# Mean of a layer norm in one VectorE operation instead of two, in an eight-core hybrid decoder layer on Trainium2

## Chip, cores and metric

The kernel runs on the 8 cores of one Trainium2 chip as one program. Each core computes its own 1,024 prompt positions (after a halo of 2,048 earlier ones) and 16 rows of the sample part. The metric is the device time of one execution in microseconds, which is that of the slowest core. Medians over several executions are compared.

## What is computed

One decoder layer: a root-mean-square norm, one input projection, dilated attention on half of the columns and a chunked spatial gate on the other half, gates, an output projection with a residual add, and a last norm. The part that the change touches is the layer norm of `vc`, 1,024 columns of the input projection, after a GELU:

```python
def _layer_norm(x, g, b):
    xf = x.astype(jnp.float32)
    mu = jnp.mean(xf, axis=-1, keepdims=True)
    var = jnp.mean(jnp.square(xf - mu), axis=-1, keepdims=True)
    y = (xf - mu) * lax.rsqrt(var + EPS)
    return (y * g + b).astype(x.dtype)
...
vc = _layer_norm(jax.nn.gelu(vc), ln_g, ln_b)
...
mixed = jnp.einsum('gts,bcsgk->bctgk', _masked_spatial(w_s), vr) + jnp.transpose(b_s)[:, :, None]
return u * mixed.reshape(B, S, D_CHUNK)
```

The normed rows (`vr` is `vc` in chunks of 128 positions) go into a masked 128x128 position-mixing product for each of 8 channel groups. The product, plus its bias, is multiplied with `gelu(u)`.

## The kernel before

Everything is written by hand for five engine queues. A list of events made by `order_p` gives the order of the work up to attention, and each engine's program walks that list and picks out its own events. Engines are coupled by semaphores alone.

The input projection runs as tiles of 16 accumulating matmuls (lines 789 and 791), first the keys and values, then `vc`, then `u` (piece 6, 7) and the queries (piece 8, 9). The `vc` part has nine blocks of rows, called positions `pos` 0 to 8 here: pos 0 is the block of the 16 sample rows, pos 1 to 8 are the eight prompt blocks of 128 rows. Each block has two tiles of 512 columns (event `E` with piece 4, then piece 5). Tiles go through four PSUM banks in turn.

For one block the layer norm is this chain:

- ScalarE, line 1025: GELU of each half, PSUM to SBUF (`vcg`), each with a row sum as its accumulator output into a column of the small statistics tile `sm` (columns `c0` and `c0 + 1`). ScalarE does the second half of a block only after the square root of the block before it, and both functions load a table.
- VectorE, lines 1256 and 1258: sum of the two columns, then times 1/1024. Line 1265: subtraction of the mean (`vcc`, 128x1024). Line 1272: square with row sum. Line 1275: variance plus epsilon.
- ScalarE, line 1039: square root. VectorE, lines 1281 and 1284: reciprocal, then the scaling by it and by `ln_g` (`vco`).
- GpSimd, line 1476 (line 1470 for pos 0): plus `ln_b`, 128x1024, two inputs in SBUF, result in `vcn`.
- TensorE, lines 832 and 834 (event `M`): the mixing product of the block, 8 matmuls. VectorE, lines 1295 and 1297: plus bias, PSUM to SBUF.

Order around these steps: on VectorE the mixing bias of block pos - 3 comes behind line 1275 of block pos, and then the reciprocal of block pos. On TensorE the mixing product of block pos - 3 comes behind the tiles of block pos; the products of blocks 6, 7 and 8 come behind the first, second and fourth tile of `u`. A mixing product waits for the bias of the product two before it (`s_mixd`), since the two share a half of PSUM. On GpSimd, between line 1476 of block 7 and that of block 8, stand two weight loads (line 1439, piece 8 and piece 7, 2,048 KB each in SBUF), whose descriptors GpSimd writes. Piece 8 (queries) is first used by the tenth tile of `u` and queries, counted from the first tile of `u`.

`s_vst` counts the small steps of the chain: four for each block before. ScalarE waits on it at line 1024 (the buffer `vcg` is free when line 1265 has read it) and at line 1038.

Of the kernel before, what the change touches and what calls it, by code (L numbers as in the profile page):

```python
# [8 lines left out]
ALU = mybir.AluOpType  # L9
# [334 lines left out]
def build_program():  # L344
# [43 lines left out]
    with ExitStack() as es:  # L388
# [3 lines left out]
        def sem(name):  # L392
            return es.enter_context(nc.semaphore(name))
# [7 lines left out]
        sm = A.f32(64)  # L401
# [136 lines left out]
        s_vst = sem("vc_stat_step")  # L538
# [67 lines left out]
        def xt_quad(g, q):  # L606

            n = 4 * GROUPS[g][1]
            return xst[:, q, 0:n].rearrange("p (j t) -> p j t", j=4)
# [345 lines left out]
        def scalar_program(E):  # L955
# [3 lines left out]
            for ev in ORDERP:  # L959
                if ev[0] == 'F':  # L960
                    g, q = ev[1], ev[2]
                    t0, nt = GROUPS[g]
                    x = xt_quad(g, q)
                    E.wait_ge(s_xin[q], 16 * (g + 1))
                    if g < NHALO:
                        if g == 0 and q == 0:
                            E.wait_ge(s_gin, 16)
                        if g >= 2 and q == 0:
                            E.wait_ge(s_nat, LAST_OF_G[g - 2] + 1)
                        for jj in range(4):  # L970
                            j = 4 * q + jj
                            E.activation(out=xnT[:, j, t0:t0 + nt], in_=x[:, jj, :], func=AF.Copy, scale=gcol[:, j:j + 1]).then_inc(s_xg, 1)  # L972
                        E.wait_ge(s_xg, 16 * g + 4 * q + 4)
                    else:
                        E.wait_ge(s_acc, adds_of_squares(g, q - 1) if q else adds_of_squares(g - 1, 3))
                    E.activation(out=squares(g, q), in_=x, func=AF.Square).then_inc(s_sq, 1)  # L976
                elif ev[0] == 'S':
                    g = ev[1]
                    n = sum(STAT_OPS[:g])
                    E.wait_ge(s_ms, n + STAT_OPS[g])  # L980
                    if g < NHALO:
                        E.activation(out=sm[:, 24:28], in_=sm[:, 20:24], func=AF.Sqrt).then_inc(s_sd, 1)
                    else:
                        w = width(g, 2)
                        E.activation(out=sm[:, 24:26], in_=sm[:, 20:22], func=AF.Sqrt).then_inc(s_sd, 1)
                        E.activation(out=sm[0:w, 26:27], in_=sm[0:w, 22:23], func=AF.Sqrt).then_inc(s_sd, 1)
                elif ev[0] == 'E':
                    k = ev[1]
                    p, n, t0, nt, g = TILES[k]
                    cc = 512 * (p % 2)  # L990
                    if k in ROPE_OF:
                        continue
                    E.wait_ge(s_nat, k + 1)
                    if p < 4:
                        if k in VSCR_OF:
                            v = VSCR_OF[k]
                            if v == 0:
                                E.wait_ge(s_v1, 2)
                            if v >= 2:
                                E.wait_ge(s_vs[v % 2], 16 * (v // 2))  # L1000
                            to = vbf[v % 2][:, :, 0:3:2, :]
                            z = nbank(k).rearrange("p (h e c) -> p h e c", h=4, e=2)
                            if g < NHALO:
                                E.wait_ge(s_rs, g + 1)
                                E.activation(out=to, in_=z, func=AF.Copy, scale=sm[:, n:n + 1]).then_inc(s_vbf, 1)  # L1005
                            else:
                                E.activation(out=to, in_=z, func=AF.Copy).then_inc(s_vbf, 1)
                        else:
                            E.activation(out=Vs[0:16, cc:cc + 512], in_=nbank(k)[0:16, :], func=AF.Copy).then_inc(s_vsd2, 1)
                        if k in OWN_OF:  # L1010
                            o = OWN_OF[k]
                            if o >= 3:
                                E.wait_ge(s_of[o % 3], 16 * (o // 3))
                            E.activation(out=of[o % 3][0:nt, :], in_=nbank(k)[0:nt, :], func=AF.Copy).then_inc(s_vf, 1)  # L1014
                            E.wait_ge(s_vf, OWNV.index(k) + 1)
                            dst = v_own[t0:t0 + 128, cc:cc + 512] if n < 24 else v_samp[:, cc:cc + 512]
                            E.dma_start(out=dst, in_=of[o % 3][0:nt, :]).then_inc(s_of[o % 3], 16)
                    elif p < 6:
                        pos, hh = CBLK.index(n), p - 4
                        c0 = 48 + 8 * (pos % 2)  # L1020
                        if pos == 0 and hh == 0:
                            E.wait_ge(s_xo, 48)
                        if pos >= 2 and hh == 0:
                            E.wait_ge(s_vst, 4 * (pos - 2) + 3)
                        E.activation(out=vcg[pos % 2][0:nt, hh * 512:(hh + 1) * 512], in_=nbank(k)[0:nt, :], func=AF.Gelu_apprx_tanh,
                                     accum_out=sm[0:nt, c0 + hh:c0 + hh + 1]).then_inc(s_gel, 1)
                    else:
                        q = MUL_OF[k]
                        if q == 0:
                            E.wait_ge(s_xfree, 1)  # L1030
                        if q >= 5:
                            E.wait_ge(s_tm, q - 4)
                        E.activation(out=sil[q % 5][:, 0:nt], in_=nbank(k)[:, 0:nt], func=AF.Gelu_apprx_tanh).then_inc(s_gel, 1)
                elif ev[0] == 'R':
                    pos = ev[1]
                    nt = own_rows((pos - 1) % 9)
                    c0 = 48 + 8 * (pos % 2)
                    E.wait_ge(s_vst, 4 * pos + 4)
                    E.activation(out=sm[0:nt, c0 + 6:c0 + 7], in_=sm[0:nt, c0 + 5:c0 + 6], func=AF.Sqrt).then_inc(s_vsd, 1)
                    if pos == 1:  # L1040
                        E.wait_ge(s_vsf, 1)
                        E.wait_ge(s_nat, LAST_OF_P[3] + 1)
                        E.activation(out=vcn_of(8)[0:16, :], in_=vco[0][0:16, :], func=AF.Copy).then_inc(s_vns, 1)

            for g in range(NFIRST):
                nt = GTILES[g][3]
# [6 lines left out]
            for ev in ORDERA:  # L1053
# [19 lines left out]
                elif ev[0] == 'GE':  # L1073
                    g = ev[1]
                    nt = GTILES[g][3]
# [12 lines left out]
            for b in range(8):  # L1088
                nt = own_rows(b)
# [96 lines left out]
        def vector_program(E):  # L1186
            for ev in ORDERP:
                if ev[0] == 'A':
                    g, q = ev[1], ev[2]
                    nt = GROUPS[g][1]  # L1190
# [13 lines left out]
                elif ev[0] == 'S':  # L1204
# [18 lines left out]
                    for b in range(DIAG_OPS[g]):  # L1223
                        w = width(g, b)
                        E.tensor_scalar(out=part[0:w, 128 * b:128 * b + w], in0=identf[0:w, 0:w], scalar1=sm[0:w, r0 + b:r0 + b + 1], scalar2=None,
                                        op0=ALU.mult).then_inc(s_dg, 1)
                elif ev[0] == 'T':
                    g = ev[1]
                    t0, nt = GROUPS[g]
# [4 lines left out]
                    else:  # L1234
# [3 lines left out]
                        for j in range(16):  # L1238
                            E.scalar_tensor_tensor(out=xnT[:, j, t0:t0 + nt], in0=xt_quad(g, j // 4)[:, j % 4, :], scalar=gcol[:, j:j + 1], in1=ps7[:, 0:nt],
                                                   op0=ALU.mult, op1=ALU.mult).then_inc(s_xo, 1)  # L1240
# [8 lines left out]
                elif ev[0] == 'E' and TILES[ev[1]][0] == 5:  # L1249
                    k = ev[1]  # L1250
                    p, n, t0, nt, g = TILES[k]
                    pos = CBLK.index(n)
                    c0 = 48 + 8 * (pos % 2)
                    g_, c_, o_ = vcg[pos % 2], vcc[pos % 2], vco[pos % 2]
                    E.wait_ge(s_gel, GELU_OF[k] + 1)
                    E.tensor_tensor(out=sm[0:nt, c0 + 2:c0 + 3], in0=sm[0:nt, c0:c0 + 1], in1=sm[0:nt, c0 + 1:c0 + 2], op=ALU.add).then_inc(s_vst, 1)  # L1256
                    E.wait_ge(s_vst, 4 * pos + 1)
                    E.tensor_scalar(out=sm[0:nt, c0 + 3:c0 + 4], in0=sm[0:nt, c0 + 2:c0 + 3], scalar1=1.0 / 1024, scalar2=None, op0=ALU.mult).then_inc(s_vst, 1)
                    E.wait_ge(s_vst, 4 * pos + 2)
                    if pos == 0:  # L1260
                        E.wait_ge(s_kt, adds_until(NKR - 1))
                        E.wait_ge(s_rof, len(OWNK))
                    if pos >= 2:
                        E.wait_ge(s_vco, pos - 1)
                    E.tensor_scalar(out=c_[0:nt, :], in0=g_[0:nt, :], scalar1=sm[0:nt, c0 + 3:c0 + 4], scalar2=None, op0=ALU.subtract).then_inc(s_vst, 1)
                    E.wait_ge(s_vst, 4 * pos + 3)
                    if pos >= 3:
                        E.wait_ge(s_vcn, pos - 2)
                    if pos == 2:
# [6 lines left out]
                elif ev[0] == 'R':  # L1276
                    pos = ev[1]
                    nt = own_rows((pos - 1) % 9)
                    c0 = 48 + 8 * (pos % 2)
# [5 lines left out]
                                           op0=ALU.mult, op1=ALU.mult).then_inc(s_vco, 1)  # L1285
                elif ev[0] == 'M':
                    pos = ev[1]
                    b = (pos - 1) % 9
                    nt = own_rows(b)
# [6 lines left out]
                    else:  # L1296
                        E.tensor_tensor(out=CT[:, :, 1024:1040].rearrange("p g (b t) -> p g b t", b=4), in0=mix_ps(pos).rearrange("p g (b t) -> p g b t", b=4),
                                        in1=bsb[:, :, 0:4].unsqueeze(2).to_broadcast([128, 8, 4, 4]), op=ALU.add).then_inc(s_mixd, 1)
                elif ev[0] == 'D':
                    k = ev[1]  # L1300
                    p, cb, t0, nt, g = TILES[k]
# [75 lines left out]
            for b in range(8):  # L1377
                nt = own_rows(b)
# [5 lines left out]
                if b >= 2:  # L1384
# [8 lines left out]
                                       op0=ALU.mult, op1=ALU.mult).then_inc(s_yn, 1)  # L1393
# [392 lines left out]
```

## Time and profile before

| what | value |
|---|---|
| executions of the kernel before | 1005.74, 1008.74, 1010.25 us (median 1008.74) |
| the profiled execution | 1007.25 us |
| span of its slowest core (core 1), first to last instruction | 1005.7 us |
| spans of the eight cores | 991.8 to 1005.7 us |
| busy share on core 1: TensorE, VectorE, ScalarE, GpSimd | 89%, 58%, 36%, 13% |
| granted TensorE clock, mean over core 1 | 0.959 of full speed |

The profiled execution's own time lies 1.5 us above the span of its slowest core. Busy shares are means over stages with different limits. In the rows further down, a time in square brackets at the end of a row is how long the engine had been idle and what released it.

### The profile page before, as it was taken

Reading aid. Unit: us, or ns where it says so; the run is one execution under the profiler, and the core shown is the slowest. Engines: PE = TensorE matmul, PEld = TensorE weight load, DVE = VectorE, ACT = ScalarE, POOL = GpSimd, SP = SyncE. Lnnn points to the kernel's source line nnn. Section 1 sums busy time; section 2 is a strip of 40 time slices with the busy share of each in tenths; the row PEclk is TensorE's granted clock in tenths of the full one; section 3 lists DMA queues with packets and bytes.
Section 4 is the critical chain, followed back from the end, with each engine's and each line's share of the span. In section 5 each row is a group of like instructions: output and inputs, shape, how many; then the busy total and the mean of one; then the engine's idle time right before and its main releaser. Section 6 shows DMA issues by size and latency. Waiting matters only on the chain.

```text
span 1005.7 us, 17299 instructions; the slowest of 8 cores (991.8 to 1005.7 us)
## 1 busy us (share of the span) xinstructions
PE 898.3 (89%) x5878; PEld 503.5 (50%) x5878; DVE 580.0 (58%) x1050; ACT 365.9 (36%) x568; POOL 135.1 (13%) x167
## 2 busy tenths in 40 slices
PE   0979999999998997899599999889888848899997
PEld 0424444444554553344366666567556636544443
DVE  2297435678789650268737557667656626623334
ACT  6060185422131111454310004656657526611112
POOL 2000000000000000122300111435333322200000
PEclk9979999999998999899799999999989979999999
DMA  9989454414243389800596684999999984815422
GB/s 249 200 206 232 95 165 119 118 38 147 67 165 102 107 156 198 161 3 1 66 213 89 74 122 89 139 185 175 192 171 188 183 181 98 208 52 210 167 99 80
DMA packets 99268, 138.53 MB, mean 138 GB/s; under 512 B 38288, under 2 KB 82448, under 8 KB 94816
## 3 DMA queue, kind: packets, MB, share of 16 engines
q0 software_dynamic: 45056, 55.53, 37.8%
q1 hardware_dynamic: 51328, 77.51, 25.2%
q10 hardware_dynamic: 2800, 4.40, 1.2%
q8 instruction: 50, 0.82, 0.3%
q14 instruction: 34, 0.28, 0.1%
HBM read 166.40 MB, written 26.54 MB: 192 GB/s over the span
## 4 chain that ended last, share of the span: by engine, by line
PE 57%; DMA 15%; DVE 12%; ACT 7%; issue 7%; POOL 1%; DVEq 0%; ACTq 0%; POOLq 0%; SPq 0%
PE ps L789 19%; PE ps L949 12%; PE ps L791 9%; DMA vscr<-arena 6%; PE ps L889 5%; PE ps L773 4%; DMA arena<-vscr 3%; DMA arena<-ckt 3%; DMA k_own<-arena 2%; PE ps L854 2%; PE ps L876 2%; ACT arena L972 2%; DVE arena L1256 1%; DVE arena L1162 1%; DVE arena L1161 1%
## 5 line engine op out<-in xcount | busy, mean ns | idle before, releaser
L791 PE MATMUL ps<-arena 128*128 128x512 bf16 (+1 forms) x1088 | 248.0, 387 | 9.0 <-ACT arena L1014 9.0
L789 PE MATMUL ps<-arena 128*128 128x352 bf16 (+2 forms) x1488 | 251.4, 329 | 1.6 <-DVE arena L1162 1.6
L789 PEld LDWEIGHTS ps<-arena 128*128 128x128 bf16 x1488 | 146.6, 99 | 101.6 <-issue 4.2
L791 PEld LDWEIGHTS ps<-arena 128*128 128x128 bf16 (+1 forms) x1088 | 107.1, 99 | 140.7 <-issue 21.1
L889 PE MATMUL ps<-arena 128*128 128x352 bf16 (+1 forms) x704 | 135.9, 322 | 1.4 <-DVE arena L1371 0.8
L1059 ACT ACTIVATE arena<-ps 128x512 bf16<-128x512 f32 x160 | 95.4, 597 | 90.8 <-PE ps L854 90.2
L949 PE MATMUL ps<-arena 128*128 128x512 bf16 (+1 forms) x576 | 124.6, 379 | 1.9 <-DVE arena L1340 1.9
L1344 DVE TENSOR_TENSOR arena<-arena 128x512 bf16<-128x512 bf16 x120 | 53.4, 449 | 71.0 <-ACT arena L1059 69.8
L949 PEld LDWEIGHTS ps<-arena 128*128 128x128 bf16 (+1 forms) x576 | 55.8, 97 | 70.5 <-issue 2.6
L876 PE MATMUL ps<-arena 128*128 128x128 bf16 (+2 forms) x736 | 64.1, 217 | 27.1 <-DMA arena<-vscr 13.1
L889 PEld LDWEIGHTS ps<-arena 128*128 128x128 bf16 x704 | 68.5, 101 | 35.6 <-issue 4.8
L876 PEld LDWEIGHTS ps<-arena 128*128 128x128 bf16 x736 | 49.1, 101 | 46.2 <-issue 30.3
L773 PE MATMUL ps<-arena 128*128 128x512 bf16 x176 | 44.2, 413 | 29.0 <-ACT arena L972 22.9
L1160 DVE TENSOR_TENSOR arena<-ps,arena 128x512 f32<-128x512 f32 (+2 forms) x80 | 46.6, 583 | 35.4 <-PE ps L789 34.9
L854 PE MATMUL ps<-arena 128*128 128x128 bf16 (+2 forms) x296 | 64.3, 293 | 1.4 <-ACT arena L1059 1.3
L1439 POOL DMA_DIRECT2D arena<-w_in x8 | 9.4, 1174 | 399.4 <-PE ps L789 333.0
L1489 POOL TENSOR_TENSOR arena<-arena 128x512 bf16<-128x512 bf16 x40 | 48.3, 1209 | 105.8 <-ACT arena L1059 105.0
L1194 DVE TENSOR_TENSOR arena<-arena 128x1024 f32<-128x1024 f32 (+2 forms) x28 | 30.1, 1074 | 54.2 <-ACT arena L976 54.2
L976 ACT ACTIVATE arena<-arena 128x2048 f32<-128x2048 f32 (+2 forms) x28 | 46.9, 1674 | 26.1 <-DVE arena L1203 14.7
L1005 ACT ACTIVATE arena<-ps,arena 128x512 bf16<-128x512 f32 x32 | 21.9, 685 | 94.7 <-PE ps L791 64.6
L1093 ACT ACTIVATE arena<-arena 128x2048 f32<-128x2048 f32 x8 | 15.3, 1910 | 91.8 <-DVE arena L1386 91.8
L1161 DVE TENSOR_TENSOR arena<-ps,arena 64x512 f32<-64x512 f32 (+2 forms) x80 | 47.2, 589 | 2.5
(133 smaller groups left out, 871.2 us busy)
## 6 DMA issues: line engine op xcount, KB each, us to landing
arena<-xt_halo SPq DMA_DIRECT2D x16, 1024.0 KB, 10.0
arena<-w_in POOLq DMA_DIRECT2D x8, 2048.0 KB, 32.5
vscr<-arena SPq DMA_DIRECT2D x48, 192.0 KB, 2.4
arena<-w_in POOLq DMA_DIRECT2D x8, 1024.0 KB, 20.5
arena<-ckt POOLq DMA_DIRECT2D x16, 512.0 KB, 14.2
arena<-cvt POOLq DMA_DIRECT2D x16, 512.0 KB, 15.3
arena<-x_own SPq DMA_DIRECT2D x8, 1024.0 KB, 5.4
y_own<-arena SPq DMA_DIRECT2D x8, 1024.0 KB, 4.5
```

The lines of the kernel that those rows point to most:

```text
L773: ins = E.matmul(out=nbank(k), lhsT=Wst[SLOT[p]][:, j, b * 128:b * 128 + 128], rhs=xnT[:, j, t0:t0 + nt], start=(j == 0), stop=(j == 15))
L789: ins = E.matmul(out=nbank(k)[:, 0:nt], lhsT=W[:, j, b * 128:(b + 1) * 128], rhs=xnT[:, j, t0:t0 + nt], start=(j == 0), stop=(j == 15))
L791: ins = E.matmul(out=nbank(k)[0:nt, :], lhsT=xnT[:, j, t0:t0 + nt], rhs=W[:, j, :], start=(j == 0), stop=(j == 15))
L854: ins = E.matmul(out=ps_unit(u)[:, c:c + 2 * nq].rearrange("p (e r i) -> p e r i", e=2, i=qs.shape[3]), lhsT=ks, rhs=qs, start=True, stop= ...
L876: ins = E.matmul(out=to, lhsT=Vt[:, vt, 64 * e:64 * e + 128], rhs=PTf[u % (LAG + 1)][:, pc].rearrange("p (r i) -> p r i", i=to.shape[2]), ...
L889: ins = E.matmul(out=gbank(g), lhsT=WG[w % 3][:, j, cs:cs + 128], rhs=xnT[:, j, t0:t0 + nt], start=(j == 0), stop=(j == 15))
L949: ins = E.matmul(out=po[0:nt, q * 512:(q + 1) * 512], lhsT=lh, rhs=rh, start=(j == 8), stop=(j == 7))
L976: E.activation(out=squares(g, q), in_=x, func=AF.Square).then_inc(s_sq, 1)
L1059: E.activation(out=PTf[u % (LAG + 1)], in_=ps_unit(u), func=AF.Exp, scale=SCALE).then_inc(s_exp, 1)
L1161: E.tensor_tensor(out=b[0:64], in0=z[64:128], in1=tab[64:128, 1], op=ALU.mult).then_inc(s_kz, 1)
L1344: E.tensor_tensor(out=PTf[u % (LAG + 1)], in0=PTf[u % (LAG + 1)], in1=unit_mask(u), op=ALU.mult).then_inc(s_pt, 1)
L1489: E.tensor_tensor(out=PTf[u % (LAG + 1)], in0=PTf[u % (LAG + 1)], in1=unit_mask(u), op=ALU.mult).then_inc(s_ptg, 1)
```

## The change

The sum of the two columns and the scaling become one `tensor_scalar`: the first half's sum is its tensor input, the second half's sum its per-row scalar (add), and 1/1024 the constant of its second step (multiply). So one operation and one semaphore wait fall away for each of nine blocks, and `s_vst` counts three steps for a block instead of four. Nothing else is moved.

```diff
                         if pos >= 2 and hh == 0:
-                            E.wait_ge(s_vst, 4 * (pos - 2) + 3)
+                            E.wait_ge(s_vst, 3 * (pos - 2) + 2)
...
-                    E.wait_ge(s_vst, 4 * pos + 4)
+                    E.wait_ge(s_vst, 3 * pos + 3)
...
                     E.wait_ge(s_gel, GELU_OF[k] + 1)
-                    E.tensor_tensor(out=sm[0:nt, c0 + 2:c0 + 3], in0=sm[0:nt, c0:c0 + 1], in1=sm[0:nt, c0 + 1:c0 + 2], op=ALU.add).then_inc(s_vst, 1)
-                    E.wait_ge(s_vst, 4 * pos + 1)
-                    E.tensor_scalar(out=sm[0:nt, c0 + 3:c0 + 4], in0=sm[0:nt, c0 + 2:c0 + 3], scalar1=1.0 / 1024, scalar2=None, op0=ALU.mult).then_inc(s_vst, 1)
-                    E.wait_ge(s_vst, 4 * pos + 2)
+                    E.tensor_scalar(out=sm[0:nt, c0 + 3:c0 + 4], in0=sm[0:nt, c0:c0 + 1], scalar1=sm[0:nt, c0 + 1:c0 + 2], scalar2=1.0 / 1024, op0=ALU.add, op1=ALU.mult).then_inc(s_vst, 1)
+                    E.wait_ge(s_vst, 3 * pos + 1)
...
-                    E.wait_ge(s_vst, 4 * pos + 3)
+                    E.wait_ge(s_vst, 3 * pos + 2)
```

## Rows read from the trace of the kernel before

**Rows 1.** The page: span, and busy us of TensorE with its share.
```profile
span 1005.7 us, 17299 instructions; the slowest of 8 cores (991.8 to 1005.7 us)
...
PE 898.3 (89%) x5878; PEld 503.5 (50%) x5878; DVE 580.0 (58%) x1050; ACT 365.9 (36%) x568; POOL 135.1 (13%) x167
```

**Rows 2.** Waits of TensorE, 412 to 500 us: in total, times, longest us.
```profile
PE ps L832 <- DVE arena L1295: 11.3, 3, 5.9
```

**Rows 3.** Timeline of TensorE: start us, us, engine line op, tiles, [idle before].
```profile
474.61 0.61 PE L832 MATMUL ps<-arena 128*128 128x128 bf16 x8 [0.98 <-DVE arena L1295]
475.06 2.55 PE L789 MATMUL ps<-arena 128*128 128x352 bf16 x16
483.46 1.01 PE L832 MATMUL ps<-arena 128*128 128x128 bf16 x8 [5.86 <-DVE arena L1295]
...
492.59 1.01 PE L832 MATMUL ps<-arena 128*128 128x128 bf16 x8 [4.43 <-DVE arena L1295]
```

**Rows 4.** Timeline of VectorE, ScalarE and GpSimd through one block, 442 to 451 us.
```profile
442.04 2.35 POOL L1476 TENSOR_TENSOR arena<-arena 128x1024 bf16<-128x1024 f32 x1 [6.39 <-DVE arena L1284]
...
442.27 2.13 DVE L1256 TENSOR_TENSOR arena<-arena 128x1 f32<-128x1 f32 x1 [0.38 <-ACT arena L1025]
...
444.51 0.15 DVE L1258 TENSOR_SCALAR arena<-arena 128x1 f32<-128x1 f32 x1
444.85 0.75 DVE L1265 TENSOR_SCALAR arena<-arena 128x1024 f32<-128x1024 f32 x1 [0.18 <-DVE arena L1258]
445.78 1.22 DVE L1272 SCALAR_TENSOR_TENSOR arena<-arena 128x1024 f32<-128x1024 f32 x1 [0.18 <-DVE arena L1265]
...
447.35 1.28 ACT L1039 ACT_TABLE_LOAD   x1 [4.60 <-DVE arena L1275]
...
448.95 0.16 DVE L1281 RECIPROCAL arena<-arena 128x1 f32<-128x1 f32 x1 [1.30 <-ACT arena L1039]
...
450.71 2.35 POOL L1476 TENSOR_TENSOR arena<-arena 128x1024 bf16<-128x1024 f32 x1 [6.32 <-DVE arena L1284]
...
450.95 2.13 DVE L1256 TENSOR_TENSOR arena<-arena 128x1 f32<-128x1 f32 x1 [0.38 <-ACT arena L1025]
```

**Rows 5.** Timeline of VectorE at block 0, then of GpSimd and VectorE at block 8.
```profile
418.10 0.15 DVE L1256 TENSOR_TENSOR arena<-arena 16x1 f32<-16x1 f32 x1 [44.49 <-ACT arena L1025]
...
487.88 2.47 POOL L1439 DMA_DIRECT2D arena<-w_in  x2
...
488.06 0.15 DVE L1258 TENSOR_SCALAR arena<-arena 128x1 f32<-128x1 f32 x1
488.39 1.20 DVE L1265 TENSOR_SCALAR arena<-arena 128x1024 f32<-128x1024 f32 x1 [0.18 <-DVE arena L1258]
491.22 1.23 DVE L1295 TENSOR_TENSOR arena<-ps,arena 128x1024 bf16<-128x1024 f32 x1
```

**Rows 6.** Attention: a copy's durations (ns min/median/max), and GpSimd's add beside one copy.
```profile
L1114 DVE COPY arena<-arena x32: 407/418/1428, 530.0 to 835.9; 32x1024 bf16<-32x1024 bf16 x32
...
754.67 1.15 POOL L1489 TENSOR_TENSOR arena<-arena 128x512 bf16<-128x512 bf16 x1 [2.35 <-ACT arena L1059]
754.67 1.42 DVE L1114 COPY arena<-arena 32x1024 bf16<-32x1024 bf16 x1
```

**Rows 7.** Windows of core 1: length, busy us of each engine, granted clock, DMA.
```profile
490.00:492.00 2.00, 0.00 (x0) 0.00 (x0) 1.89 (x4) 0.66 (x1) 0.35 (x1) 0.60 0.29 20
492.00:494.00 2.00, 1.41 (x11) 1.18 (x12) 1.33 (x3) 1.97 (x3) 0.00 (x0) 0.50 1.15 171
496.00:498.00 2.00, 2.00 (x11) 1.14 (x10) 0.83 (x1) 0.18 (x1) 1.11 (x1) 0.70 1.05 151
```

**Rows 8.** First load of line 1439 after 487 us: us to landing; TensorE after it.
```profile
DMA to landing us min/median/max: 23.7/23.7/23.7
...
500.39 89.47 PE L789 MATMUL ps<-arena 128*128 128x352 bf16 x608
```

**Rows 9.** Waits of TensorE after 494 us: core 3, core 1, core 6 (total, times, longest).
```profile
PE ps L789 <- DMA arena<-w_in: 1.2, 1, 1.2
...
PE ps L876 <- DMA arena<-vscr: 13.1, 1, 13.1
...
PE ps L876 <- DMA arena<-vscr: 4.7, 1, 4.7
```

## Prediction

> **What bounds the kernel now.** I read the page first: TensorE is busy 89% of the span [rows 1], so a change on VectorE can only matter where TensorE waits for it. The waits of TensorE between 412 and 500 us show such a place: 11.3 us in three waits for line 1295, the bias behind a mixing product [rows 2]. The timeline of TensorE gives them one by one: 0.98 us before the product of block 5, 5.86 us before block 6, 4.43 us before block 7 [rows 3]. Behind the last, TensorE runs 608 matmuls in one row [rows 8]. So what counts is when the product of block 7 may start. It waits for the bias of block 5, which started at 491.22 us behind line 1275 of block 8 [rows 5]: the whole layer norm chain down to block 8.
>
> The timeline through one block [rows 4] shows what the chain turns on. GpSimd's add starts at 442.04 and again at 450.71, a period of 8.67 us. VectorE's sum of two columns, line 1256, is recorded with 2.13 us; the same operation with GpSimd idle took 0.15 us [rows 5]. It starts 0.23 us behind GpSimd's add and ends at 444.40, 0.01 us behind that add's end (442.04 + 2.35 = 444.39). So it is held until GpSimd is through. Then follow line 1258 (0.15 us), line 1265 (start 444.85), 1272, 1275, the table load and square root, 1281, 1284, and the next add. GpSimd's add is thus on the chain. The GELU that feeds line 1256 is not: it is ready 2.1 us before line 1256 ends, and that slack is larger than any gain below.
>
> TensorE does not set the pace: it waits only in the three places, so what the chain gains, TensorE gains at block 7.
>
> **The change, part by part.**
>
> *Removed: line 1258 and its wait, nine times.* Line 1256 ends at 444.40 and line 1265 starts at 444.85, with line 1258 between; from 1258's end (444.66) to 1265's start are 0.19 us [rows 4]. The new operation is also followed directly by 1265, with that same gap. So 0.45 - 0.19 = 0.26 us fall away for each block if the new operation ends where line 1256 ends now.
>
> *Exchanged: two column inputs become one column input and a per-row scalar.* Does GpSimd's add still hold it? No row shows a one-column `tensor_scalar` that meets an add of GpSimd. One bound is that it is held as line 1256 is: 0.26 us a block. The other is that it is not. Then line 1265 gets its turn 0.15 + 0.19 us behind 442.27, at 442.61, while the add still runs, and is itself held. What does it cost to be held there? A copy with one input in SBUF, of 0.418 us by its median, took 1.42 us beside an add that started with it: it ended at 756.09, 0.27 us behind the add's end at 755.82 [rows 6]. Line 1256 (0.15 us) ended 0.01 us behind. In both, what shows behind the add is the operation's own time less about 0.14 us. Line 1265 (0.75 us) would then end 0.61 us behind the add, instead of 1.21 us (445.60 - 444.39), a gain of 0.60 us a block. A gain of nothing is excluded by the removed row; the merged operation itself may cost a little more than 0.15 us with its scalar, but in the held case that is hidden.
>
> I take held. The nearest rows are two. Line 1256 has the same one column and is held. Line 1265 has the new operation's kind, with a per-row scalar too, and took 1.20 us instead of 0.75 beside GpSimd's descriptor writing [rows 5], so one-input operations of this kind also want what GpSimd uses.
>
> The Trainium skill, "SBUF — State Buffer", section "Who interferes with whom", says that VectorE with at most one SBUF input and outside its two-port modes does not contend with GpSimd. By that rule alone the new operation would go free, and the gain would be the larger one. "VectorE: DVE Perf Modes", section "What auto-detection actually checks", lets `tensor_scalar` take the two-port mode when the outermost non-unit dimensions are even or equal in source and result. A single column has no such dimension; read as "equal", it would be held. No row here decides between the readings.
>
> *Ends of the chain, held case.* Block 0 meets no add (0.15 us) and gains the same 0.26 us. Blocks 1 to 7 gain 7 x 0.26 = 1.82. At block 8, line 1265 meets GpSimd's descriptor writing for line 1439: line 1258 at 488.06, 0.18 us behind its start at 487.88, was not held, line 1265 at 488.39 was, by 0.45 us [rows 5]. The new 1265 would come 0.25 us behind that start. If it is held, it ends where it does now and block 8 gains nothing; if it slips in first, it gains 0.26 + 0.45 = 0.71. I take nothing, since the row that was held is of the same operation. Sum at block 7's product: 0.26 + 1.82 = **2.1 us** (2.8 with the other end).
>
> *Behind it.* The load of piece 8 is issued behind GpSimd's add of block 7, so it moves by the same 2.1 us. It landed at 487.88 + 23.7 = 511.6; TensorE needs it five tiles behind 500.39, each 89.47 / 38 = 2.35 us, at 512.2 [rows 8]: 0.6 us to spare. In the held case both move together and the gain passes. The granted clock was 0.60 and 0.50 in the windows of the last wait and 0.70 at 496 to 498 us [rows 7], so the clock fell during the idle time and rose again only with work under way. The mixing product at half speed takes 1.01 against 0.61 us [rows 3]. A wait that is 2 us shorter in two places can shift this by some tenths of a microsecond in either direction; I count nothing.
>
> The sum against the profiled execution: 1007.25 - 2.1 = 1005.2 us. That execution was 1.5 us below the median of the runs shown; against the median, 1008.74 - 2.1 = **1006.6 us**.
>
> **The rivals.**
>
> *Not held.* Block 0 gains 0.26 us. Block 1 to 7 gain 0.60 each, 4.2 us. At block 8 line 1265 would already be waiting when GpSimd's add ends, ahead of the descriptor writing, and gain 0.60 + 0.45 = 1.05. Sum 5.4 us at block 7's product. But the load of piece 8 moves by only 0.26 + 4.2 = 4.4 us, and with 0.6 us to spare TensorE waits for it: the gain ends at some 4.9 us, 1008.74 - 4.9 = 1003.8 us. Core 3 shows such a wait already, 1.2 us [rows 9]. For it: the new operation has one tensor input. Against: the rows on 1265 and the copy.
>
> *Absorbed.* The load of piece 8 lands no earlier than now, because its transfer and not its issue decides (all cores load at about that time). Then TensorE keeps 0.6 us, 1008.1 us. Against it: nothing but its issue holds its start.
>
> *Slower.* Later the slowest core waits 13.1 us for one load of the values from `vscr`, another core 4.7 us [rows 9], so the landing of that load varies by 8 us between cores at the same place. With the arrivals of all cores shifted, core 1's wait may grow. It decides from a growth of 2.1 us on; at the whole spread, 8.4 us, the time would be 1008.74 - 2.1 + 8.4 = 1015.0 us. Against: all cores move by about the same amount, so their relative order stays.
>
> **How the numbers follow.** Held 0.53, not held 0.34, absorbed 0.08, slower 0.05. A measurement of this kernel can tell about 0.5% from no change, 5.0 us: below 1003.7 or above 1013.8 us. The held case stays within it but for the spread of medians (the three runs span 4.5 us), 0.03 of its chance; the not held case, at 1003.8, is cut in half, 0.17; slower by over 0.5% is the upper part of the last rival, 0.03. That gives 0.20 faster, 0.77 same, 0.03 slower. The range takes in the not held case with 2 us below it, 1001.8, and on the other side the absorbed case with some 2 us of spread, 1010.0.
>
> **What would show it.** Held: the merged line lasts about 2.1 us in blocks 3 to 8 and ends with GpSimd's add; line 1265 (now 1263) starts 0.2 us behind it and lasts 0.75; the period is 8.4 us; TensorE's three waits sum to 9.2 us. Not held: the merged line lasts 0.15 us, 1263 some 2.4 us, the period is 8.1 us, the waits sum to about 6 us and a wait for the weights of piece 8 appears at line 789. The prediction is wrong if the period shrinks but the product of block 7 isn't earlier, or if the load of piece 8 lands where it did.

## The result, and the profile after

The changed kernel took 1005.58 us in the median (23 runs) against 1009.54 us of the kernel before (23 runs); the ratio is 0.9955, with a 95% interval of 0.9933 to 0.9976, so 4.5 us less. In some executions the cores of one half of the chip ran at a lower granted clock and took longer; ratios here and below leave these executions out, the medians hold them, and of a profile taken in one only the other four cores are read. The forecast was 1006.6 us in a range of 1001.8 to 1010.0, with the change within 0.5%. The time lay in that range and the change was that small; the mechanism was not the one forecast. What happened on the chain is the rival "not held".

The page of the changed kernel, span and busy times (its profiled execution took 1005.55 us):

```profile
span 1004.0 us, 17281 instructions; the slowest of 8 cores (981.6 to 1004.0 us)
...
PE 897.8 (89%) x5878; PEld 503.1 (50%) x5878; DVE 574.2 (57%) x1041; ACT 366.4 (36%) x568; POOL 135.4 (13%) x167
```

The core that ended last is 1.7 us shorter than before [rows 1], less than the medians say; one execution is not a measurement of this change. The timeline of VectorE, ScalarE and GpSimd through one block of the changed kernel (start us, us, engine, line; in brackets the idle time and its releaser) answers to [rows 4]:

```profile
441.75 2.35 POOL L1474 TENSOR_TENSOR arena<-arena 128x1024 bf16<-128x1024 f32 x1 [5.73 <-DVE arena L1282]
441.99 0.21 DVE L1256 TENSOR_SCALAR arena<-arena 128x1 f32<-128x1 f32 x1 [0.38 <-ACT arena L1025]
442.38 2.27 DVE L1263 TENSOR_SCALAR arena<-arena 128x1024 f32<-128x1024 f32 x1 [0.18 <-DVE arena L1256]
444.83 1.23 DVE L1270 SCALAR_TENSOR_TENSOR arena<-arena 128x1024 f32<-128x1024 f32 x1 [0.18 <-DVE arena L1263]
...
449.77 2.35 POOL L1474 TENSOR_TENSOR arena<-arena 128x1024 bf16<-128x1024 f32 x1 [5.67 <-DVE arena L1282]
450.01 0.22 DVE L1256 TENSOR_SCALAR arena<-arena 128x1 f32<-128x1 f32 x1 [0.38 <-ACT arena L1025]
```

The merged operation starts 0.24 us behind GpSimd's add, as line 1256 did, and is through in 0.21 us while the add runs on. The subtraction (now line 1263) takes its place: 2.27 us recorded for 0.75 us of work. It ends at 444.65, 0.55 us behind the add's end (441.75 + 2.35 = 444.10), where it ended 1.21 us behind before. The add's period is 8.02 us instead of 8.67.

TensorE's waits between 412 and 520 us (in total, times, longest us), and its timeline:

```profile
PE ps L832 <- DVE arena L1293: 5.6, 2, 3.1
PE ps L789 <- DMA arena<-w_in: 4.0, 1, 4.0
```

```profile
475.01 2.55 PE L789 MATMUL ps<-arena 128*128 128x352 bf16 x16
480.08 0.61 PE L832 MATMUL ps<-arena 128*128 128x128 bf16 x8 [2.52 <-DVE arena L1293]
...
487.74 0.66 PE L832 MATMUL ps<-arena 128*128 128x128 bf16 x8 [3.10 <-DVE arena L1293]
...
494.97 11.88 PE L789 MATMUL ps<-arena 128*128 128x352 bf16 x80
510.88 1.41 PE L789 MATMUL ps<-arena 128*128 128x352 bf16 x8 [4.03 <-DMA arena<-w_in]
```

The waits for the bias fell from 11.3 us [rows 2] to 5.6. Counted from the first operation of block 0 (418.10 before, 419.12 after), the product of block 7 started at 74.49 before and at 68.62 after: 5.9 us earlier. On all eight cores it stood at 74.44 to 74.49 before and at 68.59 to 68.63 after. Then the second row of the waits takes a part back: the first tile on piece 8 waits 4.0 us for its weights. Counted in the same way, that tile started at about 94.1 before (512.2, as worked out in the prediction) and at 91.8 after, so this core kept some 2.3 us of its gain. The load's issue on GpSimd, and its way to landing:

```profile
484.13 2.52 POOL L1437 DMA_DIRECT2D arena<-w_in  x2
```

```profile
DMA to landing us min/median/max: 26.5/34.4/42.3
```

It was issued 4.8 us earlier in the same count (487.88 before) and took 26.5 us instead of 23.7 [rows 8]. Over the eight cores the wait was 3.5, 4.0, 1.4, 0, 0, 3.8, 0 and 2.5 us; before, only core 3 waited for this load, 1.2 us [rows 9].

The granted clock did its part too. The windows (length, busy us of each engine, clock, DMA) around and behind the last wait:

```profile
486.00:488.00 2.00, 0.26 (x5) 0.29 (x6) 1.48 (x4) 1.49 (x2) 0.65 (x1) 1.00 0.23 20
488.00:490.00 2.00, 2.00 (x14) 1.20 (x11) 1.74 (x3) 1.75 (x2) 0.08 (x1) 0.54 1.06 139
490.00:492.00 2.00, 2.00 (x11) 1.07 (x10) 1.98 (x2) 0.00 (x0) 2.00 (x1) 0.61 1.01 119
492.00:494.00 2.00, 2.00 (x16) 1.34 (x14) 0.00 (x0) 0.45 (x1) 0.27 (x1) 1.00 1.06 142
```

Before, the clock fell inside the last wait [rows 7], and the product of block 7 took 1.01 us [rows 3]. Here the wait was over first, and the product took 0.66 us. TensorE then worked at the lower of its two levels, 1.2 GHz, from about 488.2 to 491.5 us; before, it did so from 492.6 to about 497.2 (both read in windows of 0.5 us), some 4.6 us instead of 3.3. From the start of that product to the 80 matmuls behind the product of block 8 it took 7.23 us (487.74 to 494.97) instead of 7.80 (492.59 to 500.39), so the clock gave back another 0.6 us.

### The profile page after: what moved, and what is told of

The parts are those of the page before. It is cut to its first block, busy times and chain, and to the rows that moved or that the text cites. A ratio compares the mean times of both kernels' runs of the same rounds, so it can differ in the third digit from the quotient of the medians.

```text
span 1004.0 us, 17281 instructions; the slowest of 8 cores (981.6 to 1004.0 us)
## 1 busy us (share of the span) xinstructions
PE 897.8 (89%) x5878; PEld 503.1 (50%) x5878; DVE 574.2 (57%) x1041; ACT 366.4 (36%) x568; POOL 135.4 (13%) x167
## 4 chain that ended last, share of the span: by engine, by line
PE 60%; DMA 19%; DVE 9%; issue 5%; ACT 5%; POOL 1%; DVEq 0%; ACTq 0%; POOLq 0%; SPq 0%
PE ps L789 18%; PE ps L791 14%; PE ps L949 12%; DMA arena<-w_in 7%; PE ps L889 5%; DMA vscr<-arena 4%; DMA arena<-vscr 3%; DMA arena<-ckt 3%; DMA k_own<-arena 2%; PE ps L854 2%; PE ps L876 2%; PE ps L773 2%; DVE arena L1263 1%; ACT arena L1059 1%; PE ps L761 1%
## 5 line engine op out<-in xcount | busy, mean ns | idle before, releaser
L773 PE MATMUL ps<-arena 128*128 128x512 bf16 x176 | 44.7, 415 | 29.7 <-DMA arena<-w_in 23.7
```

The costliest lines, as they stand in the source:

```text
L773: ins = E.matmul(out=nbank(k), lhsT=Wst[SLOT[p]][:, j, b * 128:b * 128 + 128], rhs=xnT[:, j, t0:t0 + nt], start=(j == 0), stop=(j == 15))
```

## The experiments

The theory after the result: GpSimd's add held the old operation because of its second tensor input. The new one has none and goes free, and the subtraction behind it waits in its place. The rivals: removing an operation and a wait gained by itself; the kind or the size of the operation decides. Second question: is the gain really cut by the load of piece 8? Numbers of lines differ by 2 or 4 in kernels with inserted lines. Each kernel ran beside the kernel before.

**Exchange only.** Both operations stay; the first becomes a `tensor_scalar`.

```diff
-E.tensor_tensor(out=sm[0:nt, c0 + 2:c0 + 3], in0=sm[0:nt, c0:c0 + 1], in1=sm[0:nt, c0 + 1:c0 + 2], op=ALU.add)
+E.tensor_scalar(out=sm[0:nt, c0 + 2:c0 + 3], in0=sm[0:nt, c0:c0 + 1], scalar1=sm[0:nt, c0 + 1:c0 + 2], scalar2=None, op0=ALU.add)
```

> Both operations stay, but the first is a tensor_scalar with the second half's sum as its per-row scalar. Theory (the second tensor input was what GpSimd's add held): the first operation lasts 0.21 us, the second 0.15 us, line 1265 waits for the add and lasts about 1.9 us, and ends where it ends in the changed kernel; the period of a block is 8.0 us, the time that of the changed kernel within 0.2%. Rival (one operation and one wait less was what gained): the period stays 8.67 us and the time that of before.

The timelines of VectorE, then of GpSimd:

```profile
452.13 0.21 DVE L1256 TENSOR_SCALAR arena<-arena 128x1 f32<-128x1 f32 x1 [0.38 <-ACT arena L1025]
452.45 0.15 DVE L1258 TENSOR_SCALAR arena<-arena 128x1 f32<-128x1 f32 x1
452.78 2.01 DVE L1265 TENSOR_SCALAR arena<-arena 128x1024 f32<-128x1024 f32 x1 [0.18 <-DVE arena L1258]
```

```profile
451.89 2.34 POOL L1476 TENSOR_TENSOR arena<-arena 128x1024 bf16<-128x1024 f32 x1 [5.67 <-DVE arena L1284]
459.90 2.35 POOL L1476 TENSOR_TENSOR arena<-arena 128x1024 bf16<-128x1024 f32 x1 [5.67 <-DVE arena L1284]
```

Both short operations run through beside the add, and the period is 8.01 us with the operation still there: the whole gain on the chain comes from the exchange, none from the removal. The 0.33 us of the second operation pass while line 1265 would wait anyway. The ratio, 0.9970 (0.9944 to 0.9996), cannot be told from the changed kernel's.

**Merged, but with two tensor inputs.** One operation, whose second sum is a tensor again. It computes first sum / 1024 plus second sum, so its mean is another number.

```diff
-E.tensor_scalar(out=sm[0:nt, c0 + 3:c0 + 4], in0=sm[0:nt, c0:c0 + 1], scalar1=sm[0:nt, c0 + 1:c0 + 2], scalar2=1.0 / 1024, op0=ALU.add, op1=ALU.mult)
+E.scalar_tensor_tensor(out=sm[0:nt, c0 + 3:c0 + 4], in0=sm[0:nt, c0:c0 + 1], scalar=1.0 / 1024, in1=sm[0:nt, c0 + 1:c0 + 2], op0=ALU.mult, op1=ALU.add)
```

> One operation as in the change, but with both sums as tensor inputs (scalar_tensor_tensor). It computes first sum / 1024 plus second sum, so the mean is not the reference's. Theory (the second tensor input is held): the operation lasts 2.1 us and ends with GpSimd's add, the period is 8.4 us, the gain over before at most 2.1 us. Rival (removal alone gains all): period 8.0 us.

Its line 1256 (ns min/median/max), and GpSimd's timeline:

```profile
L1256 DVE SCALAR_TENSOR_TENSOR arena<-arena x9: 148/2130/2143, 419.8 to 485.4; 128x1 f32<-128x1 f32 x8, 16x1 f32<-16x1 f32 x1
```

```profile
443.13 2.35 POOL L1474 TENSOR_TENSOR arena<-arena 128x1024 bf16<-128x1024 f32 x1 [6.13 <-DVE arena L1282]
451.55 2.35 POOL L1474 TENSOR_TENSOR arena<-arena 128x1024 bf16<-128x1024 f32 x1 [6.06 <-DVE arena L1282]
```

Held again, and the removal alone shortens the period by 0.25 us, to 8.42: the 0.26 us of the forecast's held case. The product of block 7 started 72.35 to 72.43 us behind the first operation of block 0 over the eight cores, 2.1 us earlier than before, as that case's sum had it. The ratio is 0.9981 (0.9952 to 1.0011); 2.1 us would be 0.9979.

**Two columns.** The merged `tensor_scalar` on two columns, of which the first is the mean.

```diff
-E.tensor_scalar(out=sm[0:nt, c0 + 3:c0 + 4], in0=sm[0:nt, c0:c0 + 1], scalar1=sm[0:nt, c0 + 1:c0 + 2], scalar2=1.0 / 1024, op0=ALU.add, op1=ALU.mult)
+E.tensor_scalar(out=sm[0:nt, c0 + 2:c0 + 4], in0=sm[0:nt, c0:c0 + 2], scalar1=sm[0:nt, c0 + 1:c0 + 2], scalar2=1.0 / 1024, op0=ALU.add, op1=ALU.mult)
...
-in0=g_[0:nt, :], scalar1=sm[0:nt, c0 + 3:c0 + 4]
+in0=g_[0:nt, :], scalar1=sm[0:nt, c0 + 2:c0 + 3]
```

> The merged tensor_scalar works on two columns instead of one and writes two, of which the first is the mean. If a tensor_scalar of an even count takes both ports, as line 1265 does, and a single column does not: it is held, lasts 2.1 us, period 8.4 us, waits of TensorE for the bias about 9 us. Rival (no short tensor_scalar takes both ports, whatever its count): it lasts 0.21 us, period 8.0 us.

```profile
L1256 DVE TENSOR_SCALAR arena<-arena x9: 217/2132/2142, 416.1 to 481.8; 128x2 f32<-128x2 f32 x8, 16x2 f32<-16x2 f32 x1
```

One column more, and the same operation is held for the whole add: 0.217 us at block 0, 2.132 in the median. TensorE's waits for the bias are 8.2 to 12.1 us over the cores, and the ratio is 0.9986 (0.9967 to 1.0005). The two-column form also writes one column further left and takes in the column of its scalar; the first is no cause, since the exchange-only kernel writes its one column at the same place and is not held. So what counts is neither the kind alone nor the duration: a `tensor_scalar` on a single column goes free of GpSimd, on two columns it does not.

**The changed kernel again**, beside these three and once more in the last group:

> The changed kernel once more, beside the three others: merged line 0.21 us, period 8.0 us, ratio to before 0.994 to 0.998. If its gain is the wait for the load of piece 8 less 5.9 us, cores whose load lands early gain more.

Ratio 0.9979 (0.9954 to 1.0004), waits for piece 8 of 0 to 5.9 us over the cores. The last group gave 0.9951 (0.9915 to 0.9988). With the long series, that makes three measurements from 0.995 to 0.998, or 2 to 5 us: the size of the gain is known no better than that. The waits for piece 8 in the last group were 0 to 6.3 us.

> The changed kernel on the same chip: ratio to before 0.994 to 0.998, its profile with waits for piece 8 of 0 to 6 us over the cores.

**Load of piece 8 ahead of the add of block 7**, in the changed kernel and in the kernel before:

```diff
         for q in range(4, 10):
-            if k == LAST_OF_P[PREV_PIECE[q]] + 1:
+            if q != 8 and k == LAST_OF_P[PREV_PIECE[q]] + 1:
                 ev.append(('W', q))
...
+            if p == 4 and pos == 8:
+                ev.append(('W', 8))
             if p == 4 and pos >= 1:
                 ev.append(('R', pos - 1))
```

> The changed kernel with the load of piece 8 issued ahead of GpSimd's add of block 7 instead of behind it (some 8 us earlier). Theory (the load takes back part of what the chain gained): the wait of TensorE for piece 8 (0 to 4.0 us over the cores) is gone, and the time is 1 to 3 us below the changed kernel. Rival (the load's landing is set by the transfers of all cores, or the time is lost elsewhere): time of the changed kernel.

> The same earlier load in the kernel before, whose wait for piece 8 is 0 to 1.2 us. Theory: within 0.1% of before, 1 us faster at most. If the earlier load helps by itself (less crowded later transfers), it gains 2 us or more here as well.

In the changed kernel no core waits for piece 8 any more; the waits of the slowest core between 405 and 525 us:

```profile
PE ps L834 <- DVE arena L1295: 6.5, 2, 3.5
PE ps L793 <- ACT arena L1016: 3.9, 1, 3.9
```

The ratio to before is 0.9938 (0.9906 to 0.9969). It lies 1 to 4 us below the three measurements of the changed kernel, but the intervals overlap, and the two did not run side by side; that the wait is gone is shown, its price in the median is not resolved. In the kernel before the same edit gives 0.9999 (0.9970 to 1.0027): there the load was in time, as [rows 8] said.

**GpSimd's add behind the square of the next block**, in the changed kernel, alone and with the early load:

```diff
                         if pos == 8:
                             E.wait_ge(s_xfree, 1)
+                        if pos < 8:
+                            E.wait_ge(s_vsq, pos + 2)
                         E.tensor_tensor(out=vcn_of(b), in0=vco[pos % 2], in1=lnb, op=ALU.add).then_inc(s_vcn, 1)
```

> The changed kernel with GpSimd's add of blocks 1 to 7 waiting until VectorE has squared the next block. Theory (GpSimd's add holds the chain): line 1263 lasts 0.75 us again, the period falls from 8.0 to about 6.6 or to TensorE's own pace of 7.35 us, TensorE's waits for the bias fall from 5.6 us to under 1.5 us; but the load of piece 8 stands behind the add of block 7, so TensorE waits more for it and the time gains 0 to 2 us over the changed kernel. Rival (the add's place does not matter): period 8.0 us.

> Both together. Theory: neither the waits for the bias (5.6 us) nor the wait for piece 8 (up to 4 us) are left, 5 to 8 us below the changed kernel, ratio to before about 0.988 to 0.991. Rival (what is saved here is lost in the waits for loads in attention): no faster than the better of the two single edits.

Alone, the ratio is 0.9940 (0.9910 to 0.9969), near the changed kernel's, and here is why, in the waits of core 4 between 405 and 540 us (the last four cores are read):

```profile
PE ps L789 <- DMA arena<-w_in: 5.9, 1, 5.9
PE ps L791 <- ACT arena L1014: 3.8, 1, 3.8
PE ps L832 <- POOL arena L1476: 1.9, 1, 1.9
```

No wait for the bias is left, one of 1.9 us for an add, and the wait for piece 8 has grown to 5.9, 10.0, 10.7 and 7.9 us on the four cores. Most of what the chain gives, this load takes. With both edits (subtraction, GpSimd's adds, waits of core 7):

```profile
L1265 DVE TENSOR_SCALAR arena<-arena x9: 741/754/2327, 418.8 to 475.2; 128x1024 f32<-128x1024 f32 x8, 16x1024 f32<-16x1024 f32 x1
```

```profile
443.00 2.35 POOL L1478 TENSOR_TENSOR arena<-arena 128x1024 bf16<-128x1024 f32 x1 [4.15 <-DVE arena L1272]
449.50 2.36 POOL L1478 TENSOR_TENSOR arena<-arena 128x1024 bf16<-128x1024 f32 x1 [4.15 <-DVE arena L1272]
...
462.79 2.35 POOL L1478 TENSOR_TENSOR arena<-arena 128x1024 bf16<-128x1024 f32 x1 [4.45 <-DVE arena L1272]
470.14 2.35 POOL L1478 TENSOR_TENSOR arena<-arena 128x1024 bf16<-128x1024 f32 x1 [5.00 <-DVE arena L1272]
```

```profile
PE ps L834 <- POOL arena L1478: 1.9, 1, 1.9
```

The subtraction is back at 0.754 us (the 2.327 is block 1, which meets the add of block 0 that was not moved). The period is 6.50 us and then 7.35, which is TensorE's own pace: in the kernel before, the products that waited for nothing started at 444.06, 451.41, 458.76 and 466.12 us. Of waiting 1.9 us are left. The ratio is 0.9869 (0.9827 to 0.9911), a little better than expected, and 0.9848 (0.9811 to 0.9884) when repeated. Against the 0.9951 of the changed kernel in the same group that is 1% more: this version beats both kernels.

> The kernel of e7 once more beside e8, for its interval: ratio to before 0.985 to 0.990.

**The same two edits on the two old operations:**

> The kernel before (sum of two columns and scaling, two operations) with both edits of e7: add behind the square of the next block, load of piece 8 early. Theory (what the change is worth is the wait for GpSimd's add that it moves off the short operation): with that add out of the way line 1256's operation lasts 0.15 us, and the time is that of e7 within 0.2%, 1.0 to 1.5% below before. Rival (the merged operation is worth something by itself): 2 us or more above e7.

```profile
L1258 DVE TENSOR_TENSOR arena<-arena x9: 149/160/2117, 423.6 to 480.2; 128x1 f32<-128x1 f32 x8, 16x1 f32<-16x1 f32 x1
```

The old sum of two columns takes 0.160 us; the 2.117 is block 1, which meets the add of block 0 that was not moved. The ratio is 0.9861 (0.9814 to 0.9908, from three executions), inside the intervals of the merged form. On the chain the old form is still 0.20 us a block longer (the adds are 6.70 us apart instead of 6.50), but that is under TensorE's own pace of 7.35: TensorE waits 2.1 us for the last add instead of 1.9 on six cores, and 3.6 on two. So with the add out of the way no value of the merging shows in the time.

## Why the prediction was right and wrong

- **The place** was right: TensorE waited at the products of blocks 6 and 7 for the bias, whose way goes through the whole chain, and what the chain gained TensorE had at block 7's product.
- **Held or not held** was the step that failed. The forecast took "held" from the two nearest rows, line 1256 with the same column and line 1265 of the same kind. Each shared one property with the new operation and differed from it in another, and the differing one was what mattered: the second tensor input (two-inputs kernel, 2.130 us) and the width (two columns, 2.132 us). The new operation, with neither, took 0.21 us beside the add. A row that shares one property with a new operation did not bound it.
- **The sizes** held in both cases. Held: 0.26 us a block and 2.1 in sum forecast, 0.25 and 2.1 measured in the two-inputs kernel. Not held: 0.60 a block forecast, 0.65 measured (8.67 to 8.02), since the subtraction ends 0.55 us behind the add and not 0.61. At block 7's product the prediction gave 5.4 us for this rival (its terms 0.26, 4.2 and 1.05 add up to 5.5), and 5.9 were measured.
- **The removal itself**, which the forecast's sum rested on, is worth nothing in the changed kernel (exchange only: period 8.01 us).
- **The load of piece 8** was named for the rival, with 0.6 us to spare and a wait of about 0.4. Its size was off: up to 4.0 us. On the slowest core the transfer took 2.8 us longer, and TensorE needed the weights 6.4 us earlier (5.9 and the clock's 0.6), while the load was issued only 4.8 us earlier. Why the transfer took longer is open: the eight cores issue this load within some 10 us (477.9 to 487.6, each counted from its own start), but no run here separates their transfers.
- **The clock** was counted as nothing in the forecast, with some tenths of a microsecond left open in either direction; it gave 0.6 us.
- **The rule of the page.** "SBUF — State Buffer", section "Who interferes with whom", in the Trainium skill: a VectorE operation with at most one SBUF input, outside the two-port modes, does not contend with GpSimd. The trace agrees for one column (0.21 us beside the add). By "VectorE: DVE Perf Modes", section "What auto-detection actually checks", in the Trainium skill, an even count takes a one-source operation on SBUF into a two-port mode. The trace agrees for two columns, which were held (2.13 us). The prediction left open a reading by which a single column counts as "equal" and is held; the measurement decides against that reading.
- **The number** 1006.6 us lay near 1005.58 by luck. It was counted from 1008.74 us, and in the longer series the kernel before took 1009.54; the ratio's interval is a gain of 2.4 to 6.8 us, and 2.1 lies just outside it. The range from 1001.8 to 1010.0 held both the forecast's case and its rival, so a time inside it could not tell them apart; the trace did. The not-held rival's gain of 4.9 us was the better one.

## What to carry to other kernels

A short operation recorded with many times its usual duration, ending when another engine's instruction ends, is being held; ask what it shares with that instruction before costing its removal. Turning the second tensor input of a one-column operation into a per-row scalar frees it, but the wait only moves to the next operation that the holder also holds (here the subtraction), so the larger gain is in moving the holder: here GpSimd's add, whose result nobody needs soon. And when a stage gets shorter, look at the loads issued from inside it: one with 0.6 us to spare took back a part of this gain, and most of a larger one.

## What the runs showed of the hardware

- One `tensor_scalar` on 128x1 float32 took 0.21 us beside GpSimd's add, and the same operation on 128x2 took 2.13 us. The prediction had the single column held as well.
- A per-row scalar costs 0.06 us on such an operation: 0.214 us against 0.153 for the one with constants alone.
- What shows of a held operation behind the holder's end is its own time less 0.13 to 0.20 us: 0.01 us for one of 0.15, 0.27 for one of 0.42, 0.55 for one of 0.75.
- TensorE's granted clock was still 1.00 in the window from 486 to 488 us, 1.7 us of which were the end of an idle time of 3.10 us, and 0.54 and 0.61 of full speed in the two windows behind it, from 488 to 492 us, while the engine was busy all through them.
